# Chunk states of a two-block sequence mixer: a ring of eight chunks, the next stage's loads behind it, decay differences on ScalarE

## Chip, cores and metric

The kernel runs on 8 cores of one Trainium2 chip. The metric is the device time in microseconds of the slowest core. Each core gets all inputs and returns its own 256 of 2048 rows. The cores exchange nothing.

## Reference

Two blocks follow each other. The first (an S5 scan, a short convolution and gated output rows) is not touched. The second is a bidirectional state-space mixer with a Fourier part, then a SwiGLU. What the change touches is the state-space part:

```python
a_cs = jnp.cumsum(aq, axis=2)
a_end = a_cs[:, :, -1]
st = jnp.einsum('bcsgn,bcsgr,bcsgrp->bcgrpn', Bq, jnp.exp(a_end[:, :, None] - a_cs), xq)
...
seg = a_cs[:, :, :, None] - a_cs[:, :, None]
decay = jnp.exp(jnp.where(lower, seg, -jnp.inf))
scores = jnp.einsum('bcqgn,bcsgn->bcqsg', Cq, Bq)
y_diag = jnp.einsum('bcqsg,bcqsgr,bcsgrp->bcqgrp', scores, decay, xq)
y_off = jnp.einsum('bcqgn,bcgrpn,bcqgr->bcqgrp', Cq, h_in, jnp.exp(a_cs))
```

The sequence has 16 chunks of 128 rows and the context two more. There are 12 heads of 64 columns in 4 groups, a state of 128, and both directions. The reference walks the chunks in order. The kernel sums over chunks instead, each weighted by the decay of everything between it and the core's own rows.

## The kernel before, in words

Every core computes all columns of the second block's projections for all 18 chunks and stores them to DRAM as `s_xbc` (128 partitions, chunk, 14 tiles of 128 columns). Then `carried_states` (tiles named `st_...`) makes the two states that enter the core's own two chunks, `ssd_outputs` (tiles `so_...`) makes the outputs of these chunks, and `output_rows_and_feed_forward` (tiles `ff_...`) the rest. Each of the three is one block: all engines meet at a barrier behind it, so a stage begins on no engine before SP, too, has issued its last transfer of the stage before.

`carried_states` goes over 17 chunks i in the list `order`: the two of the context, 14 far ones, and last the second-to-last own chunk. Per chunk:

- SP loads 10 of the 14 tiles (128x1280) into `st_xc`, a ring of NX = 3 (L2381). From the fourth on it first waits until the chunk that held the place has been turned.
- TensorE turns the ten tiles into the PSUM tile `st_pst` (L2304, ten transposes). It does this for chunk i+1 ahead of the state products of chunk i.
- ScalarE copies them to `st_rows` in one operation of 128x1280 (L2444).
- GpSimd scales the rows with the weights into `st_xw` (L2462), one operation for a job. A context chunk has two jobs, every other has one.
- TensorE makes the states in `st_pss` (L2312, two banks used in turn).
- VectorE adds them to `m_hf` and `m_hb` (L2505, L2508, for the own chunk L2511 and L2515) and waits for its own result before it frees the bank.

Beside this run the decays of the own two chunks, 24 rows of heads each, in `m_decay` (every row on all partitions, 128x3072 a chunk):

- ScalarE takes the exponential of eight heads at a time into `m_grown` (L2448), six times, from i = 4.
- VectorE then replaces `m_decay` by min(decay − own column, 0), one head (128x128) an operation, six behind a chunk, 48 in all, from i = 5 (`between_rows`, L2492).
- ScalarE takes the exponential of that (L2452), six times, from i = 8.
- GpSimd multiplies half of `m_grown` by the own tiles in eight pieces (L2471), behind the chunks 9 to 16.

SP's order within the stage is written out by hand. Among the chunk loads stand those of `st_sides`, `m_dc` (decay columns), `m_decay` (L2390), the own chunks with all 14 tiles as `m_xc` (L2394), and what only the next stage reads (L2375): `m_y`, `m_skip`, two rows of output weights `m_w_raw`, and `m_gain`. `m_skip` (twice 64x6) and `m_gain` (128x6) are loaded element by element. SP waits for all of the last kind at the end of the stage. In the next stage ScalarE copies the output weights (`split`, L2530), for k from 2 on with `m_gain` as factor, and VectorE reads `m_skip` and `m_y` in `take` (L2705, L2710).

Of the kernel before, what the change touches and what calls it, by code (L numbers as in the profile page):

```python
# [9 lines left out]
ALU = mybir.AluOpType  # L10
ACT = mybir.ActivationFunctionType

P = 128
# [2312 lines left out]
def carried_states(nc, xbc, side, weights, decay_totals, hf, hb, own, ident):  # L2326
# [6 lines left out]
    NX = 3  # L2333
# [10 lines left out]
    EXP, SUB = 8, 6  # L2344
    grow_at = {4 + p: p for p in range(OWN_CH * H2 // EXP)}
    between_at = {5 + p: p for p in range(OWN_CH * H2 // SUB)}
    fall_at = {8 + (EXP * (p + 1) - 1) // SUB: p for p in range(OWN_CH * H2 // EXP)}
# [6 lines left out]
    with Mem(nc, "st") as m:  # L2354
        xc = m.sb("xc", P, NX, TS, P)
# [5 lines left out]
        sides_in, cleared, turned, kept, weighted, made, taken, link = (m.sem(n) for n in (  # L2361
            "sides_in", "cleared", "turned", "kept", "weighted", "made", "taken", "link"))
        dc_in, own_in, grow_done, fallen, between, reached = (m.sem(n) for n in (
            "dc_in", "own_in", "grow_done", "fallen", "between", "reached"))
# [3 lines left out]

        @block.sync
        def _(sp):  # L2370
            loads = [0]

            def load_own(to, of, **kw):
                loads[0] += 1
                sp.dma_start(to, of, **kw).then_inc(own_in, 16)  # L2375

            for i, c in enumerate(order):

                if i >= NX:
                    sp.wait_ge(turned, i - NX + 1)  # L2380
                sp.dma_start(xc[:, i % NX, :, :], xbc[:, c, 0:TS, :]).then_inc(loaded[i % NX], 16)  # L2381
                if i == 0:
                    sp.dma_start(sides[:, :, :].rearrange("p s t -> p (s t)"), every_partition(side.rearrange("s t -> (s t)")))\
                      .then_inc(sides_in, 16)

                if i == 2:
                    sp.dma_start(dc[:, :, :], own["decay_cols"].rearrange("c p x -> p c x")).then_inc(dc_in, 16)
                if i in (3, 5):
                    s = (i - 3) // 2
                    sp.dma_start(decay[:, s, :, :].rearrange("p h l -> p (h l)"),  # L2390
                                 every_partition(own["decay_rows"][s, :, :].rearrange("h l -> (h l)"))).then_inc(decay_in[s], 16)
                if i in (7, 8):
                    s = i - 7
                    sp.dma_start(own["xc"][:, s, :, :], xbc[:, s, :, :]).then_inc(xc_in[s], 16)  # L2394
                if i in (10, 11):
                    s = i - 10
                    at = slice(s * P, (s + 1) * P)
                    load_own(own["y"][:, s, KF:, :], own["silu_z"][:, :, at].rearrange("k p l -> p k l"))
                    load_own(own["y"][:, s, 0:KF, :], own["y_fourier"][:, :, at].rearrange("k p l -> p k l"))
                if i == 12:  # L2400
                    for g in range(2):
                        load_own(own["skip"][HD * g:HD * g + HD, :], own["d_skip"][g::2].partition_broadcast(HD),
                                 allow_slow_non_contiguous=True)
                    for k in range(2):
                        load_own(own["w_raw"][:, k, :], own["w_out"][k * P:(k + 1) * P, :])
                    load_own(own["gain"][:, :], columns(own["g_ssd"], XR), allow_slow_non_contiguous=True)

            sp.wait_ge(own_in, 16 * loads[0])

        @block.tensor  # L2410
        def _(pe):
            def turn(i):
                pe.wait_ge(loaded[i % NX], 16 * (i // NX) + 16)

                if i:
                    pe.wait_ge(kept, i)
                turn_chunk(nc, xc[:, i % NX, :, :], pst, TS, ident).then_inc(turned, 1)
# [19 lines left out]
        def _(act):  # L2437
            nc.scalar.preload_act_table(ACT.Exp)
            for i in range(len(order)):
# [4 lines left out]
                nc.scalar.activation(rows[:, i % 2, :, :], pst[:, 0:TS, :], ACT.Copy).then_inc(kept, 1)  # L2444
                if i in grow_at:
                    c, hs = heads_of(grow_at[i], EXP)
                    act.wait_ge(decay_in[c], 16)
                    nc.scalar.activation(grown[:, c, hs, :], decay[:, c, hs, :], ACT.Exp).then_inc(grow_done, 1)  # L2448
                if i in fall_at:
                    c, hs = heads_of(fall_at[i], EXP)  # L2450
                    act.wait_ge(between, EXP * (fall_at[i] + 1))
                    nc.scalar.activation(decay[:, c, hs, :], decay[:, c, hs, :], ACT.Exp).then_inc(fallen, 1)  # L2452
# [22 lines left out]
        def _(dve):  # L2475
# [9 lines left out]
            def between_rows(p):  # L2485

                c, hs = heads_of(p, SUB)
                dve.wait_ge(dc_in, 16)
                dve.wait_ge(grow_done, (SUB * (p + 1) - 1) // EXP + 1)
                for h in range(hs.start, hs.stop):  # L2490
                    at = COL_A + 32 * (h // HEADS) + h % HEADS
                    nc.vector.tensor_scalar(decay[:, c, h, :], decay[:, c, h, :], dc[:, c, at:at + 1], 0.0, ALU.subtract, ALU.min)\  # L2492
                      .then_inc(between, 1)
# [685 lines left out]
```

## Time and profile before

| | |
|---|---|
| median of 3 runs | 1873.01 us (1752.0 to 1914.92) |
| the profiled execution | 1747.63 us |
| its span (first to last instruction of the slowest core) | 1745.9 us |
| spans of the 8 cores | 1726.8 to 1745.9 us |
| busy: TensorE, VectorE, ScalarE, GpSimd | 90%, 58%, 34%, 16% of the span |
| TensorE's clock over the span, slowest core | 0.963 |
| HBM | 127 GB/s over the span |

The span is from the first to the last instruction; some 2 us of the execution's time lie around it. The stage of the change is near 1359 to 1447 us. There TensorE's busy digits in the page's 40 slices fall from 9 to 6 and DMA's rise to 7 and 5. Busy shares over the whole span say nothing on it: the stage has to be read by itself, and in it what each engine waited for. A granted clock of 1.0 is TensorE's higher level (2.4 GHz), 0.5 the lower (1.2 GHz).

### The profile page before, as it was taken

Reading aid. Unit: us, or ns where it says so; the run is one execution under the profiler, and the core shown is the slowest. Engines: PE = TensorE matmul, PEld = TensorE weight load, DVE = VectorE, ACT = ScalarE, POOL = GpSimd, SP = SyncE. Lnnn points to the kernel's source line nnn. Section 1 sums busy time; section 2 is a strip of 40 time slices with the busy share of each in tenths; the row PEclk is TensorE's granted clock in tenths of the full one; section 3 lists DMA queues with packets and bytes.
Section 4 is the critical chain, followed back from the end, with each engine's and each line's share of the span. In section 5 each row is a group of like instructions: output and inputs, shape, how many; then the busy total and the mean of one; then the engine's idle time right before and its main releaser. Section 6 shows DMA issues by size and latency. Waiting matters only on the chain. (4 is left out here: it accounts for less than half of the span.)

```text
span 1745.9 us, 21595 instructions; the slowest of 8 cores (1726.8 to 1745.9 us)
## 1 busy us (share of the span) xinstructions
PE 1575.4 (90%) x8589; PEld 1326.0 (76%) x8589; DVE 1010.0 (58%) x1552; ACT 595.0 (34%) x891; POOL 287.1 (16%) x287
## 2 busy tenths in 40 slices
PE   2999999999999997899997898999999666679997
PEld 2788876677777777788886897888888666569996
DVE  4554622156978407653442656899998288455444
ACT  4632212211111117443432772233332242343343
POOL 0111010100100004011221781111111344000000
PEclk9999999999999999999998999999999788789999
DMA  8825134254554352334423442222331751445551
GB/s 242 271 73 129 49 70 109 75 174 162 170 169 156 103 188 97 109 97 121 124 83 122 146 135 53 66 91 73 98 97 53 244 186 47 135 138 190 191 193 73
DMA packets 99651, 222.69 MB, mean 128 GB/s; under 512 B 28168, under 2 KB 52760, under 8 KB 94544
## 3 DMA queue, kind: packets, MB, share of 16 engines
q1 hardware_dynamic: 84832, 178.74, 32.2%
q0 software_dynamic: 12416, 38.38, 7.8%
q10 hardware_dynamic: 2304, 4.20, 0.6%
q8 instruction: 68, 1.11, 0.3%
q14 instruction: 31, 0.25, 0.1%
HBM read 183.53 MB, written 37.76 MB: 127 GB/s over the span
## 5 line engine op out<-in xcount | busy, mean ns | idle before, releaser
L113 PE MATMUL fc_ps<-fc_x_hi,fc_w_hi 128*128 128x512 f32 x768 | 306.0, 398 | 10.4 <-DVE fc_x_lo L126 10.4
L113 PE MATMUL fc_ps<-fc_x_hi,fc_w_lo 128*128 128x512 f32 x768 | 300.9, 392 | 0.0
L113 PE MATMUL fc_ps<-fc_x_lo,fc_w_hi 128*128 128x512 f32 x768 | 300.7, 392 | 0.0
L2226 DVE SCALAR_TENSOR_TENSOR mc_acc<-mc_ps,mc_taps,mc_acc 128x488 f32<-128x488 f32 (+2 forms) x324 | 216.5, 668 | 16.5 <-DVEq L2231 6.9
L113 PEld LDWEIGHTS fc_ps<-fc_x_hi,fc_w_hi 128*128 128x128 f32 x768 | 145.3, 189 | 68.9 <-issue 37.1
L113 PE MATMUL mc_ps<-m_h_hi,mc_w_hi 128*128 128x512 f32 (+1 forms) x480 | 172.0, 358 | 9.8 <-DVEq L2231 5.0
L113 PE MATMUL mc_ps<-m_h_lo,mc_w_hi 128*128 128x512 f32 (+1 forms) x480 | 171.0, 356 | 0.0
L113 PE MATMUL mc_ps<-m_h_hi,mc_w_lo 128*128 128x512 f32 (+1 forms) x480 | 170.7, 356 | 0.0
L113 PEld LDWEIGHTS fc_ps<-fc_x_hi,fc_w_lo 128*128 128x128 f32 x768 | 145.1, 189 | 31.1
L113 PEld LDWEIGHTS fc_ps<-fc_x_lo,fc_w_hi 128*128 128x128 f32 x768 | 145.4, 189 | 28.9
L113 PEld LDWEIGHTS mc_ps<-m_h_hi,mc_w_hi 128*128 128x128 f32 x480 | 91.4, 190 | 24.2 <-issue 5.8
L113 PE MATMUL ff_psg<-ff_h_hi,ff_wg_hi 128*128 128x256 f32 x352 | 101.2, 287 | 6.2 <-DVE ff_h_lo L126 4.3
L113 PEld LDWEIGHTS mc_ps<-m_h_lo,mc_w_hi 128*128 128x128 f32 x480 | 91.5, 191 | 12.9 <-issue 0.2
L113 PEld LDWEIGHTS mc_ps<-m_h_hi,mc_w_lo 128*128 128x128 f32 x480 | 91.4, 190 | 12.8
L113 PE MATMUL ff_psg<-ff_h_lo,ff_wg_hi 128*128 128x256 f32 x352 | 100.9, 287 | 0.0
L113 PE MATMUL ff_psg<-ff_h_hi,ff_wg_lo 128*128 128x256 f32 x352 | 100.9, 287 | 0.0
L2094 ACT ACTIVATE mc_acc<-mc_acc 128x512 f32<-128x512 f32 (+1 forms) x54 | 31.1, 577 | 164.3 <-DVE mc_acc L2226 164.3
L126 DVE TENSOR_TENSOR fc_w_lo<-m_shared,fc_w_hi 128x1024 fp32r<-128x1024 f32 x40 | 48.8, 1224 | 58.3 <-ACT fc_w_hi L612 57.5
L2285 POOL DMA_DIRECT2D s_xbc<-mc_acc x54 | 40.3, 746 | 234.1 <-ACT mc_acc L2094 221.8
L113 PEld LDWEIGHTS ff_psg<-ff_h_hi,ff_wg_hi 128*128 128x128 f32 x352 | 68.9, 196 | 7.7 <-issue 4.7
L113 PEld LDWEIGHTS ff_psg<-ff_h_lo,ff_wg_hi 128*128 128x128 f32 x352 | 69.0, 196 | 0.7
L612 ACT ACTIVATE fc_w_hi<-m_shared 128x1024 fp32r<-128x1024 f32 x40 | 42.3, 1058 | 79.4 <-PE fc_ps L113 65.5
(388 smaller groups left out, 3270.2 us busy)
## 6 DMA issues: line engine op xcount, KB each, us to landing
m_place<-in_w_ada_dram SPq DMA_DIRECT2D x24, 1024.0 KB, 7.2
m_shared<-in_w_mix_dram SPq DMA_DIRECT2D x40, 512.0 KB, 4.2
ff_wg<-in_w_gate_dram SPq DMA_DIRECT2D x22, 512.0 KB, 5.6
ff_wg<-in_w_up_dram SPq DMA_DIRECT2D x22, 512.0 KB, 6.5
ff_wd<-in_w_down_dram SPq DMA_DIRECT2D x22, 512.0 KB, 4.6
st_xc<-s_xbc SPq DMA_DIRECT2D x17, 640.0 KB, 8.8
m_x_rows<-in_w_mix_dram SPq DMA_DIRECT2D x20, 512.0 KB, 3.8
s_xbc<-mc_acc POOLq DMA_DIRECT2D x40, 256.0 KB, 2.7
```

The costliest lines, as they stand in the source:

```text
L113: mm = nc.tensor.matmul(to, left[x], right[y], start=(first and p == 0), stop=(last and p == 2))
L126: return nc.vector.tensor_tensor(lo, x, hi.bitcast(F32), ALU.subtract)
L612: nc.scalar.activation(w_hi[:, i % WS, :, :], wt[:, r % RAW, :, :], ACT.Copy).then_inc(his, 1)
L2094: nc.scalar.activation(acc[:, s % AR, 0:size], acc[:, s % AR, 0:size], ACT.Silu).then_inc(silu, 1)
L2226: last = nc.vector.scalar_tensor_tensor(out=to[:, :, lo:hi], in0=of[:, :, lo + k - half:hi + k - half], scalar=taps[:, t, k:k + 1], in1=to ...
L2285: pool.dma_start(to, of).then_inc(stored[s % AR], 16)
```

## The change

- The ring `st_ring` holds eight chunks, and chunk 16 is not loaded: it is read from the own tiles `m_xc` of the same chunk (`chunk(i)`).
- SP issues the decay rows and own tiles at other places between the chunks, and everything for the next stage after the last chunk load. It doesn't wait for these. Four semaphores that live over both stages are awaited by their readers in `ssd_outputs`, and `m_gain` there by the first copy that uses it.
- The differences go from VectorE to ScalarE as relu(column − decay), one head an operation, with the exponential of the negative behind them. Each step of eight heads is spread over two chunks: exponential and four differences, then four differences and the second exponential. They lie on chunks 3 to 14.
- A chunk is turned and copied in two parts, four tiles and six, each with a semaphore, so that the first tiles of the next chunk may be turned while ScalarE copies the rest.
- `w_hi` and `w_lo` are placed after the stage, and the own tiles lie on the other side of memory.

```diff
...
-    NX = 3
+    NX = 8
...
-    EXP, SUB = 8, 6
-    grow_at = {4 + p: p for p in range(OWN_CH * H2 // EXP)}
-    between_at = {5 + p: p for p in range(OWN_CH * H2 // SUB)}
-    fall_at = {8 + (EXP * (p + 1) - 1) // SUB: p for p in range(OWN_CH * H2 // EXP)}
+    EXP = 8
+    GROW_FROM = 3
+    grow_at = {GROW_FROM + 2 * p: p for p in range(OWN_CH * H2 // EXP)}
+    fall_at = {GROW_FROM + 2 * p + 1: p for p in range(OWN_CH * H2 // EXP)}
     reach_at = {9 + p: p for p in range(OWN_CH * SG)}
...
-        xc = m.sb("xc", P, NX, TS, P)
+        ring = m.sb("ring", P, NX, TS, P)
...
+        LAST = len(order) - 1
+        FRONT = 4
+        def chunk(i):
+            return own["xc"][:, OWN_CH - 1, 0:TS, :] if i == LAST else ring[:, i % NX, :, :]
         @block.sync
         def _(sp):
-            loads = [0]
-            def load_own(to, of, **kw):
-                loads[0] += 1
-                sp.dma_start(to, of, **kw).then_inc(own_in, 16)
-            for i, c in enumerate(order):
+            def load_decay(s):
+                sp.dma_start(decay[:, s, :, :].rearrange("p h l -> p (h l)"),
+                             every_partition(own["decay_rows"][s, :, :].rearrange("h l -> (h l)"))).then_inc(decay_in[s], 16)
+            def load_own_chunk(s):
+                sp.dma_start(own["xc"][:, s, :, :], xbc[:, s, :, :]).then_inc(xc_in[s], 16)
+            for i, c in enumerate(order[:LAST]):
                 if i >= NX:
                     sp.wait_ge(turned, i - NX + 1)
-                sp.dma_start(xc[:, i % NX, :, :], xbc[:, c, 0:TS, :]).then_inc(loaded[i % NX], 16)
+                sp.dma_start(ring[:, i % NX, :, :], xbc[:, c, 0:TS, :]).then_inc(loaded[i % NX], 16)
                 if i == 0:
                     sp.dma_start(sides[:, :, :].rearrange("p s t -> p (s t)"), every_partition(side.rearrange("s t -> (s t)")))\
                       .then_inc(sides_in, 16)
+                if i == 1:
+                    sp.dma_start(dc[:, :, :], own["decay_cols"].rearrange("c p x -> p c x")).then_inc(dc_in, 16)
                 if i == 2:
-                    sp.dma_start(dc[:, :, :], own["decay_cols"].rearrange("c p x -> p c x")).then_inc(dc_in, 16)
-                if i in (3, 5):
-                    s = (i - 3) // 2
-                    sp.dma_start(decay[:, s, :, :].rearrange("p h l -> p (h l)"),
-                                 every_partition(own["decay_rows"][s, :, :].rearrange("h l -> (h l)"))).then_inc(decay_in[s], 16)
-                if i in (7, 8):
-                    s = i - 7
-                    sp.dma_start(own["xc"][:, s, :, :], xbc[:, s, :, :]).then_inc(xc_in[s], 16)
-                if i in (10, 11):
-                    s = i - 10
-                    at = slice(s * P, (s + 1) * P)
-                    load_own(own["y"][:, s, KF:, :], own["silu_z"][:, :, at].rearrange("k p l -> p k l"))
-                    load_own(own["y"][:, s, 0:KF, :], own["y_fourier"][:, :, at].rearrange("k p l -> p k l"))
-                if i == 12:
-                    for g in range(2):
-                        load_own(own["skip"][HD * g:HD * g + HD, :], own["d_skip"][g::2].partition_broadcast(HD),
-                                 allow_slow_non_contiguous=True)
-                    for k in range(2):
-                        load_own(own["w_raw"][:, k, :], own["w_out"][k * P:(k + 1) * P, :])
-                    load_own(own["gain"][:, :], columns(own["g_ssd"], XR), allow_slow_non_contiguous=True)
-            sp.wait_ge(own_in, 16 * loads[0])
+                    load_decay(0)
+                if i == 5:
+                    load_own_chunk(0)
+                if i == 7:
+                    load_decay(1)
+                if i == 10:
+                    load_own_chunk(1)
+            for s in range(OWN_CH):
+                at = slice(s * P, (s + 1) * P)
+                sp.dma_start(own["y"][:, s, KF:, :], own["silu_z"][:, :, at].rearrange("k p l -> p k l")).then_inc(own["y_in"], 16)
+                sp.dma_start(own["y"][:, s, 0:KF, :], own["y_fourier"][:, :, at].rearrange("k p l -> p k l")).then_inc(own["y_in"], 16)
+            for k in range(2):
+                sp.dma_start(own["w_raw"][:, k, :], own["w_out"][k * P:(k + 1) * P, :]).then_inc(own["weights_in"], 16)
+            for g in range(2):
+                sp.dma_start(own["skip"][HD * g:HD * g + HD, :], own["d_skip"][g::2].partition_broadcast(HD),
+                             allow_slow_non_contiguous=True).then_inc(own["skip_in"], 16)
+            sp.dma_start(own["gain"][:, :], columns(own["g_ssd"], XR), allow_slow_non_contiguous=True).then_inc(own["gain_in"], 16)
         @block.tensor
         def _(pe):
             def turn(i):
-                pe.wait_ge(loaded[i % NX], 16 * (i // NX) + 16)
+                if i == LAST:
+                    pe.wait_ge(xc_in[OWN_CH - 1], 16)
+                else:
+                    pe.wait_ge(loaded[i % NX], 16 * (i // NX) + 16)
+                of = chunk(i)
+                if i:
+                    pe.wait_ge(front_kept, i)
+                turn_chunk(nc, of[:, 0:FRONT, :], pst[:, 0:FRONT, :], FRONT, ident)
                 if i:
                     pe.wait_ge(kept, i)
-                turn_chunk(nc, xc[:, i % NX, :, :], pst, TS, ident).then_inc(turned, 1)
+                turn_chunk(nc, of[:, FRONT:, :], pst[:, FRONT:, :], TS - FRONT, ident).then_inc(turned, 1)
             def states(j):
                 i = jobs[j][0]
...
         @block.scalar
         def _(act):
             nc.scalar.preload_act_table(ACT.Exp)
+            def distances(p, part):
+                c, hs = heads_of(p, EXP)
+                for h in range(hs.start + part * EXP // 2, hs.start + (part + 1) * EXP // 2):
+                    at = COL_A + 32 * (h // HEADS) + h % HEADS
+                    nc.scalar.activation(decay[:, c, h, :], decay[:, c, h, :], ACT.Relu, scale=-1.0, bias=dc[:, c, at:at + 1])\
+                      .then_inc(between, 1)
             for i in range(len(order)):
                 act.wait_ge(turned, i + 1)
                 if i >= 2:
                     act.wait_ge(made, last_job[i - 2] + 1)
-                nc.scalar.activation(rows[:, i % 2, :, :], pst[:, 0:TS, :], ACT.Copy).then_inc(kept, 1)
+                nc.scalar.activation(rows[:, i % 2, 0:FRONT, :], pst[:, 0:FRONT, :], ACT.Copy).then_inc(front_kept, 1)
+                nc.scalar.activation(rows[:, i % 2, FRONT:, :], pst[:, FRONT:TS, :], ACT.Copy).then_inc(kept, 1)
                 if i in grow_at:
                     c, hs = heads_of(grow_at[i], EXP)
                     act.wait_ge(decay_in[c], 16)
                     nc.scalar.activation(grown[:, c, hs, :], decay[:, c, hs, :], ACT.Exp).then_inc(grow_done, 1)
+                    act.wait_ge(dc_in, 16)
+                    act.wait_ge(grow_done, grow_at[i] + 1)
+                    distances(grow_at[i], 0)
                 if i in fall_at:
                     c, hs = heads_of(fall_at[i], EXP)
+                    distances(fall_at[i], 1)
                     act.wait_ge(between, EXP * (fall_at[i] + 1))
-                    nc.scalar.activation(decay[:, c, hs, :], decay[:, c, hs, :], ACT.Exp).then_inc(fallen, 1)
+                    nc.scalar.activation(decay[:, c, hs, :], decay[:, c, hs, :], ACT.Exp, scale=-1.0).then_inc(fallen, 1)
         @block.gpsimd
         def _(pool):
...
             def settled():
                 dve.wait_ge(link, n[0])
-            def between_rows(p):
-                c, hs = heads_of(p, SUB)
-                dve.wait_ge(dc_in, 16)
-                dve.wait_ge(grow_done, (SUB * (p + 1) - 1) // EXP + 1)
-                for h in range(hs.start, hs.stop):
-                    at = COL_A + 32 * (h // HEADS) + h % HEADS
-                    nc.vector.tensor_scalar(decay[:, c, h, :], decay[:, c, h, :], dc[:, c, at:at + 1], 0.0, ALU.subtract, ALU.min)\
-                      .then_inc(between, 1)
             then(nc.vector.memset(hf[:, :, :], 0.0))
             then(nc.vector.memset(hb[:, :, :, :], 0.0))
...
                 settled()
                 dve.sem_inc(taken, 1)
-                if i in between_at and j == last_job[i]:
-                    between_rows(between_at[i])
...
             def split(k):
                 if k >= 2:
                     act.wait_ge(w_in[k % 2], 16 * (k // 2))
+                else:
+                    act.wait_ge(own["weights_in"], 32)
+                if k == KF:
+                    act.wait_ge(own["gain_in"], 16)
                 output_weights_hi(nc, w_hi, w, gain, k).then_inc(w_his, 1)
             def root(c):
...
             def take(c):
                 dve.wait_ge(first_y, c + 1)
+                dve.wait_ge(own["skip_in"], 32)
+                dve.wait_ge(own["y_in"], 16 * 2 * OWN_CH)
...
-            w_hi, w_lo = m2.sb_r("w_hi", P, KD, D), m2.sb_r("w_lo", P, KD, D)
             w_raw, gain = m2.sb("w_raw", P, 2, D), m2.sb("gain", P, SW // P)
-            with Mem(nc, "m4") as m4:
+            y_in, weights_in, skip_in, gain_in = (m2.sem(n) for n in ("y_in", "weights_in", "skip_in", "gain_in"))
+            with Mem(nc, "m4", side="right") as m4:
...
                 carried_states(nc, d["s_xbc"], d["chunk_side"], weights, decay_totals, hf, hb, own, ident)
+                w_hi, w_lo = m2.sb_r("w_hi", P, KD, D), m2.sb_r("w_lo", P, KD, D)
                 ssd_outputs(nc, decay_totals, hf, hb, own, w_hi, w_lo, y_hi, y_lo, ident, ones)
```

How instructions stand now on SP. This is the end of SP's part of the stage before, from the load of chunk 11 on. `m_y`, `m_skip`, `m_w_raw` and `m_gain` are the next stage's:

```order
L2381 DMA st_xc<-s_xbc 128x1280
L2375 DMA m_y<-s_z 128x6x128
L2375 DMA m_y<-s_y 128x2x128
L2381 DMA st_xc<-s_xbc 128x1280
L2375 DMA m_skip<-in_d_skip_dram 64x6x1 x2
L2375 DMA m_w_raw<-in_w_out_dram 128x1024 x2
L2375 DMA m_gain<-in_g_ssd_dram 128x6x1
L2381 DMA st_xc<-s_xbc 128x1280 x4
L89 UNCONDITIONAL_BRANCH
L2584 UNCONDITIONAL_BRANCH
```

The same end after the change, again from chunk 11 on:

```order
L2389 DMA st_ring<-s_xbc 128x1280 x5
L2407 DMA m_y<-s_z 128x6x128
L2408 DMA m_y<-s_y 128x2x128
L2407 DMA m_y<-s_z 128x6x128
L2408 DMA m_y<-s_y 128x2x128
L2410 DMA m_w_raw<-in_w_out_dram 128x1024 x2
L2412 DMA m_skip<-in_d_skip_dram 64x6x1 x2
L2414 DMA m_gain<-in_g_ssd_dram 128x6x1
L89 UNCONDITIONAL_BRANCH
L2599 UNCONDITIONAL_BRANCH
```

The small and the next-stage loads moved behind all chunk loads, and chunk 16's load is gone. The decay rows and own tiles stay among the chunks.

ScalarE before, chunks 9 and 10 with the decays between (`m_grown` and `m_decay`, eight heads each):

```order
L2444 ACTIVATE st_rows<-st_pst 128x1280
L2448 ACTIVATE m_grown<-m_decay 128x1024
L2452 ACTIVATE m_decay<-m_decay 128x1024
L2444 ACTIVATE st_rows<-st_pst 128x1280
L2452 ACTIVATE m_decay<-m_decay 128x1024
```

ScalarE after, chunks 3 and 4, the first two with decay work:

```order
L2466 ACTIVATE st_rows<-st_pst 128x512
L2467 ACTIVATE st_rows<-st_pst 128x768
L2471 ACTIVATE m_grown<-m_decay 128x1024
L2458 ACTIVATE m_decay<-m_decay,m_dc 128x128 x4
L2466 ACTIVATE st_rows<-st_pst 128x512
L2467 ACTIVATE st_rows<-st_pst 128x768
L2458 ACTIVATE m_decay<-m_decay,m_dc 128x128 x4
L2479 ACTIVATE m_decay<-m_decay 128x1024
```

Each copy became two. Four differences follow the first exponential and four stand ahead of the second. This pair of chunks comes six times in a row.

## Rows read from the trace of the kernel before

**Rows 1.** SP's timeline in the chunk states: start us, us, SP's queue, line, operation, names, count

```profile
1359.05 0.33 SPq L2381 DMA_DIRECT2D st_xc<-s_xbc  x1
...
1409.25 7.72 SPq L2375 DMA_DIRECT2D m_gain<-in_g_ssd_dram  x1
1417.02 12.12 SPq L2381 DMA_DIRECT2D st_xc<-s_xbc  x4
```

**Rows 2.** VectorE's timeline, one group of differences, and the stage's end

```profile
1422.55 1.26 DVE L2492 TENSOR_SCALAR m_decay<-m_decay,m_dc 128x128 f32<-128x128 f32 x6 [0.22 <-DVE m_hb L2508]
...
1446.00 0.95 DVE L2515 TENSOR_TENSOR m_hb<-m_hb,st_pss 128x768 f32<-128x768 f32 x1
1447.95 1.76 DVE L2686 TENSOR_TENSOR m_grown<-m_grown,m_xc 128x1536 f32<-128x1536 f32 x1
```

**Rows 3.** Windows: stretch, us, busy and count of PE PEld DVE ACT POOL, PEclk, DMA, GB/s

```profile
1370.00:1380.00 10.00, 10.00 (x62) 9.96 (x61) 3.81 (x4) 3.25 (x3) 4.38 (x3) 0.85 1.02 297
1380.00:1390.00 10.00, 5.92 (x39) 4.86 (x38) 5.82 (x6) 4.83 (x5) 4.42 (x3) 1.00 0.98 285
1390.00:1400.00 10.00, 7.10 (x38) 6.81 (x39) 2.32 (x4) 3.72 (x4) 1.69 (x2) 0.66 0.96 340
1400.00:1410.00 10.00, 8.89 (x61) 7.62 (x61) 9.56 (x21) 8.06 (x8) 6.23 (x5) 1.00 1.00 318
1410.00:1420.00 10.00, 5.97 (x31) 5.01 (x29) 9.57 (x17) 3.64 (x4) 6.01 (x6) 0.83 0.18 58
```

**Rows 4.** Tiles m_decay and st_xc: their DMA issues (ns, starts) and landing times

```profile
L2390 SPq DMA_DIRECT2D m_decay<-s_decay_rows x2: 634/651/668, 1366.1 to 1375.9; - x2
...
DMA to landing us min/median/max: 13.3/13.8/14.2
...
L2381 SPq DMA_DIRECT2D st_xc<-s_xbc x1: 1998/1998/1998, 1417.0 to 1417.0; - x1
...
DMA to landing us min/median/max: 9.3/9.3/9.3
```

**Rows 5.** TensorE's timeline: transposes of a chunk (x10) and state products (x8)

```profile
1368.81 1.79 PE L2304 MATMUL st_pst<-all_ident,st_xc 128*128 128x128 f32 x10 [3.11 <-DMA st_xc<-s_xbc]
...
1381.92 1.31 PE L2304 MATMUL st_pst<-all_ident,st_xc 128*128 128x128 f32 x10 [1.44 <-DMA st_xc<-s_xbc]
...
1426.39 2.40 PE L2304 MATMUL st_pst<-all_ident,st_xc 128*128 128x128 f32 x10 [7.61 <-DMA st_xc<-s_xbc]
1428.58 2.62 PE L2312 MATMUL st_pss<-st_xw,st_rows 128*128 128x192 f32 x8
1431.04 1.26 PE L2304 MATMUL st_pst<-all_ident,st_xc 128*128 128x128 f32 x10
...
1433.71 1.28 PE L2304 MATMUL st_pst<-all_ident,st_xc 128*128 128x128 f32 x10
```

**Rows 6.** Groups of instructions, 1358 to 1452 us: busy us, mean ns, idle before them

```profile
L2462 POOL TENSOR_TENSOR st_xw<-st_rows,m_weights 128x768 f32<-128x768 f32 x19 | 28.2, 1486 | 52.5 <-ACT st_rows L2444 40.0 <-PE st_pss L2312 12.5
...
L2492 DVE TENSOR_SCALAR m_decay<-m_decay,m_dc 128x128 f32<-128x128 f32 x48 | 19.6, 476 | 1.8 <-DVE m_hb L2508 1.8
L2508 DVE SCALAR_TENSOR_TENSOR m_hf<-st_pss,st_sides,m_hf 128x768 f32<-128x768 f32 x14 | 14.2, 1011 | 17.1 <-PE st_pss L2312 16.6 <-DVE m_hb L2508 0.4
...
L2471 POOL TENSOR_TENSOR m_grown<-m_grown,m_xc 128x384 f32<-128x384 f32 x8 | 8.0, 998 | 0.0
```

**Rows 7.** Groups of ScalarE by shape, whole span: the nearest forms to the new ones

```profile
L641 ACT ACTIVATE m_shared<-fc_ps 128x512 f32<-128x512 f32 x16 | 9.6, 598 | 73.0 <-PE fc_ps L113 73.0
...
L2657 ACT ACTIVATE so_xd<-m_y 128x768 f32<-128x768 f32 x2 | 1.7, 834 | 1.1 <-DVE m_y L2710 1.1
...
L2659 ACT ACTIVATE so_sm<-so_pss,so_eps 128x128 f32<-128x128 f32 x2 | 0.7, 368 | 4.1 <-PE so_pss L2632 4.1
```

**Rows 8.** ScalarE's timeline: a copy and the exponential behind it

```profile
1398.47 1.24 ACT L2444 ACTIVATE st_rows<-st_pst 128x1280 f32<-128x1280 f32 x1 [1.06 <-PE st_pst L2304]
1399.60 1.06 ACT L2448 ACTIVATE m_grown<-m_decay 128x1024 f32<-128x1024 f32 x1
```

More of the change, by code:

```diff
@@ L2360, in carried_states @@
         pss = [m.ps(f"pss{i}", P, 2, NB) for i in range(2)]
[L2361 to L2364, printed above, removed]
+        sides_in, turned, front_kept, kept, weighted, made, taken, link = (m.sem(n) for n in (
+            "sides_in", "turned", "front_kept", "kept", "weighted", "made", "taken", "link"))
+        dc_in, grow_done, fallen, between, reached = (m.sem(n) for n in (
+            "dc_in", "grow_done", "fallen", "between", "reached"))
         decay_in, xc_in = ([m.sem(f"{n}{c}") for c in range(OWN_CH)] for n in ("decay_in", "xc_in"))
@@ L3111, in program @@
                        "silu_z": d["s_z2"], "decay_rows": d["s_decay_rows"], "decay_cols": d["s_decay_cols"],
-                       "y_fourier": d["s_y2"], "d_skip": d["d_skip_2"][0], "g_ssd": d["g_ssd_2"][0]}
+                       "y_fourier": d["s_y2"], "d_skip": d["d_skip_2"][0], "g_ssd": d["g_ssd_2"][0],
+                       "y_in": y_in, "weights_in": weights_in, "skip_in": skip_in, "gain_in": gain_in}
                 carried_states(nc, d["s_xbc"], d["chunk_side"], weights, decay_totals, hf, hb, own, ident)
+                w_hi, w_lo = m2.sb_r("w_hi", P, KD, D), m2.sb_r("w_lo", P, KD, D)
                 ssd_outputs(nc, decay_totals, hf, hb, own, w_hi, w_lo, y_hi, y_lo, ident, ones)
```

## Prediction, made before the changed kernel was run

> **What bounds the kernel now.** I read the change first: it touches one stage, the chunk states, and some waits of the next. On the timeline SP issues that stage's first load at 1359.05 and VectorE starts the next stage at 1447.95 [rows 1, 2]. So the stage holds 89 us, 5% of the span, and the whole gain or loss has to be found there; every core works alone, so what this stage saves comes off the end.
>
> Next the windows [rows 3]. The reader is to see two different limits. From 1370 to 1410 the 16 DMA engines are busy without a break (share 0.96 to 1.02) at 297, 285, 340 and 318 GB/s, 310 on the mean, while VectorE is busy for 3.8, 5.8, 2.3 and 9.6 of each 10 us. From 1410 to 1420 DMA falls to 58 GB/s though the last four chunks have not even been asked for, and VectorE is busy for 9.57 of 10 us.
>
> Why DMA stops is in SP's timeline [rows 1]: the issue of `m_gain` (768 single elements) holds SP from 1409.25 for 7.72 us, and only then, at 1417.02, are the next chunks asked for. Their landing takes 9.3 us [rows 4], so TensorE's transposes wait 7.61 us and start at 1426.39 [rows 5]. That the next stage's small loads stand between the chunks of this one is the larger fault. Behind it lies VectorE: 48 decay differences cost it 19.6 us [rows 6], so it would be late even with the chunks there.
>
> A chunk's own work is short. At the full clock one follows another on TensorE after 2.67 us (1431.04 to 1433.71); at half clock after 4.65 (1426.39 to 1431.04), with the transposes at 2.40 for 1.26 [rows 5]. GpSimd needs 1.49 a job [rows 6]. VectorE's step without differences is about 2.2 (two operations of 1.01 and, as an estimate, 0.2 for the wait on its own result) [rows 6].
>
> **The change part by part.** I follow three streams after the change and take the latest.
>
> *DMA.* Sizes from the shapes: a chunk 0.655 MB, decay rows of one own chunk 1.573, `m_xc` 0.918, `m_dc` 0.197. SP now asks for eight chunks without a wait. Chunk 1 reached TensorE at 1368.81 [rows 5]; nothing ahead of it changes. From there, at 310 GB/s: `m_dc`, chunk 2, decay 0 and chunk 3 are 3.08 MB, 9.9 us, chunk 3 at 1378.7. Chunks 4 and 5, `m_xc` 0, chunks 6 and 7, decay 1 and chunk 8 are 5.77 MB, 18.6 us, chunk 8 at 1397.3. Chunks 9 and 10, `m_xc` 1 and 11 to 15 are 5.51 MB, 17.8 us, chunk 15 at 1415.1. Chunk 16 costs nothing: its data is `m_xc` 1, long in. At 285 or 340 GB/s chunk 15 lands at 1419 or 1411. The decay rows were 13.3 and 14.2 us under way [rows 4], among other loads, so they may weigh more than their bytes; I leave that to the range.
>
> *ScalarE.* Nothing here shows the new operations; the nearest rows bound them [rows 7]. The front copy (512 columns from PSUM) is 0.60, the rest (768) 0.83. Neighbours overlap by about 0.1: the 1.24 us copy at 1398.47 is followed at 1399.60 [rows 8]. A distance, 128 columns with a column as bias, is 0.368 by the nearest row, so 0.27 from start to start, four in 1.2 us. The exponential, the same form as before, is 1.05 [rows 8]. With about 0.05 for the wait on its own result, a chunk of 3 to 14 costs 0.60 + 0.83 + 1.05 + 1.2 − 0.2 + 0.05 = 3.5 us. Bounds: 3.2 if a distance takes 0.2, 4.0 if each takes the full 0.368. All of these lie above TensorE's 2.67, so ScalarE sets the pace over twelve chunks. It starts chunk 3 at about 1380.0, could take chunk 8 at 1397.5, and gets it from DMA later: chunk 8 lands at 1397.3 and is turned at half clock, 2.40 us, since TensorE will have stood for some microseconds. Copy 8 starts at 1399.8, copy 15 after seven more steps at 1424.3.
>
> Here a rule of the skill stands against the change. The trace: six differences on VectorE take 1.26 us when it is undisturbed [rows 2], but 476 ns each on the mean of all 48 [rows 6]. The Trainium skill, page "ScalarE: Activation LUTs", section "Rules for kernel authors", says to use VectorE, not ScalarE, for relu, min and add. By it the differences stay, at 2.2 + 1.26 = 3.4 us a chunk at best, which is no better than 3.5; by the measured mean it is 2.2 + 2.9 = 5.1 us and the move pays. I go by the mean.
>
> *Split of the transposes.* TensorE may turn four tiles while the rest is copied. With ScalarE as the pace this hides nothing more until the end, and the extra start of a copy (0.60 + 0.83 − 0.1 against 1.24) is in the sum. Worth zero, between −1 and +1 us.
>
> *Tail.* Copy 15 at 1424.3, both parts done 1425.6; six transposes 0.9, copy 16 1.35, GpSimd 1.6, states 1.6, and VectorE's multiply and add 2.0 bring 1433.1. The next stage began 1.0 us after the last add (1446.95 to 1447.95 [rows 2]): 1434.1.
>
> *Loads behind the ring.* `m_y` (1.05 MB), `m_w_raw` (1.05 MB), then `m_skip` and `m_gain`. They are no longer awaited at the stage's end but SP still must issue them before the common barrier. 1415.1 + 6.8 is 1422 for the big ones; the small ones then. In the next stage they are wanted much later: the first output weights some 6 us after its start, `m_gain` behind these, `m_skip` and `m_y` after about 26 us. New waits there cost nothing. If SP's issue is late, they delay the start of all engines; that is the third case.
>
> *The rest.* Own `y_in`, `weights_in`, `skip_in` and `gain_in` and the moved tiles change no work. The order of the SP queue otherwise stays, and GpSimd's 2.5 us a chunk (1.49 + 1.0 [rows 6]) stays under 3.5.
>
> **Sum.** 1447.95 − 1434.1 = 13.8 us less. The profiled execution took 1747.63 us (span 1745.9), so 1733.8, rounded 1734. The median of the runs shown is 1873.01, their spread 1752.0 to 1914.92, and the profiled one agrees with the lowest; my number stands against 1747.63, not against the median.
>
> **Rivals.**
> *DMA paces (20%).* Distances run under the copies' shadow cheaper than I think, or DMA is slow at chunk 8 only. For: DMA was the limit for 40 us [rows 3]. Against: 3.2 is my lowest ScalarE step, above 2.67. Chunk 15 at 1415.1, turned and copied 1417.7, tail 8.5: 1426.2. Gain 21.7, 1726; at 340 GB/s 1722.
>
> *SP holds the barrier (15%).* For it: the issue of `m_gain` alone held SP for 7.72 us [rows 1], and the small loads left DMA near idle for 10 us [rows 3]. If these come one after the other behind the last large load, 1422 + 7.7 + 10 = 1440 and all engines wait for SP until then; the next stage starts at 1441, a gain of 7: 1741. Against it: SP has a lead, since chunk 15 may be asked for as soon as chunk 7 is turned, and the two times overlapped before.
>
> *The change does not do what it says (5%).* Chunks land together rather than in order, since more are outstanding, and the early ones come late; DMA-bound starts then eat what the tail gives: within 4 us of before, 1746.
>
> *Slower: TensorE at half clock (5%).* With eight chunks in hand the pace is ScalarE's 3.5, so TensorE, with 2.6 us of work, stands 0.9 in each step. A stand of 7.6 us did lower its clock (2.40 for ten transposes), one of 1.44 did not (1.31) [rows 5]. If the small ones do, TensorE's step is 4.65 and it is the bound: turned 3 at 1380, copy 15 at 1380 + 12 × 4.65 = 1435.8, tail 1.3 + 8.5 + 3.5 for half clock, 1449.1: 1.2 us slower, 1749. It decides from a step of about 4.6 us.
>
> **How the numbers follow.** My forecast has 55%, with 1729 to 1739 of its own: the ScalarE step of 3.2 gives −2.1, one of 4.0 gives +3.5, and DMA at chunk 8 another ±2. The range goes to 1721 for the case of DMA pace and to 1750 for the slower one with the spread of a run, so it holds all cases but their own tails. 2% (35 us) is about what a measurement of this kernel can tell from no change. Faster by over that would need a stage of 54 us, less than DMA needs for its bytes (16 chunks and the decay and own tiles, 15.7 MB, 51 us, and the tail): 2%. Slower by over that: 2%, for a wait nobody sees here. Same: 96%.
>
> **What would show it.** Right: no DMA pause before the last chunk (the windows at 300 GB/s until about 1415 and chunk 15 in at 1415 ± 4); ScalarE busy without large gaps from chunk 9 to 14, 3.5 us a chunk; VectorE's 48 differences gone and its idle time waiting for `st_pss`; next stage 74 to 76 us after the first load. Wrong: a distance over 0.4 us, transposes at 2.4 us throughout, SP's `m_gain` issue ending after the last addition, or a new wait in the next stage for `m_w_raw`, `m_skip` or `m_y`.

## The result, and the profile after

The changed kernel takes 1736.17 us (median of 42 runs, 1730.79 to 1900.78) where the kernel before takes 1748.20 (42 runs on the same chips, 1741.47 to 1914.92). The ratio is 0.9944 with a 95% interval of 0.9926 to 0.9962: a gain of 0.6%, 10 us, well inside 2%. The profiled execution took 1733.43 us (span 1731.7, core 3), against 1747.63 before. In some runs the cores of one die or of both run at a lower clock for the whole run: the ratios leave these out, and where it fell on a profile the stage is read from the undisturbed cores alone.

Of the stages behind the projections only the chunk states changed. On the median of the cores the stage behind it took 45.2 us before and 45.4 after, the last one 244.6 and 245.2. I measure the stage from VectorE's clearing of `m_hb` to its first operation of the next stage: 85.2 us before on the median of the eight cores, 74.9 after. The prediction's own sign, the time from SP's first load to that operation, is 78.4 us on core 3, where it had named 74 to 76.

The windows of the slowest core, as [rows 3] (columns: PE, PEld, DVE, ACT, POOL busy and count, PEclk, DMA share, GB/s):

```profile
1370.00:1380.00 10.00, 5.88 (x38) 5.13 (x36) 3.82 (x4) 1.66 (x3) 4.66 (x4) 0.99 0.99 272
1380.00:1390.00 10.00, 9.08 (x53) 8.48 (x54) 3.89 (x4) 7.39 (x16) 2.95 (x2) 0.84 1.02 327
1390.00:1400.00 10.00, 5.95 (x39) 4.94 (x38) 5.83 (x6) 9.74 (x21) 4.42 (x3) 1.00 0.99 275
1400.00:1410.00 10.00, 8.03 (x48) 7.49 (x49) 3.89 (x4) 6.53 (x13) 3.32 (x3) 0.83 1.00 370
1410.00:1420.00 10.00, 7.98 (x54) 6.85 (x52) 5.58 (x6) 9.84 (x23) 6.87 (x6) 1.00 0.98 270
1420.00:1430.00 10.00, 8.21 (x54) 7.15 (x54) 5.40 (x7) 8.91 (x18) 6.92 (x7) 1.00 0.16 29
```

DMA no longer pauses from 1410 to 1420 (270 GB/s where [rows 3] have 58), and VectorE is at 5.6 us of 10 where it was at 9.6. ScalarE now has the busiest stretches. SP's timeline, for [rows 1], shows the next stage's loads behind the last chunk:

```profile
1382.48 13.01 SPq L2389 DMA_DIRECT2D st_ring<-s_xbc  x5
1395.53 1.27 SPq L2407 DMA_DIRECT2D m_y<-s_z  x1
1396.84 11.60 SPq L2408 DMA_DIRECT2D m_y<-s_y  x1
...
1418.22 0.60 SPq L2414 DMA_DIRECT2D m_gain<-in_g_ssd_dram  x1
```

The issue of `m_gain` ends at 1418.8, 19 us before the next stage begins, and the issue of one `m_y` piece that held SP for 11.60 us delayed nobody, since all chunks had been asked for. The tile's view of `m_decay`, for [rows 4], and the load that SP issued last in the ring (at 1395.2):

```profile
L2379 SPq DMA_DIRECT2D m_decay<-s_decay_rows x2: 617/700/783, 1361.9 to 1367.9; - x2
...
DMA to landing us min/median/max: 16.5/23.4/30.2
```

```profile
st_ring<-s_xbc SPq DMA_DIRECT2D x1, 640.0 KB, 20.5
```

So the decay rows are in at 1378.4 and 1398.1, and chunk 15 at 1415.7. TensorE's timeline, for [rows 5]:

```profile
1400.91 2.40 PE L2304 MATMUL st_pst<-all_ident,st_ring 128*128 128x128 f32 x10 [3.51 <-DMA st_ring<-s_xbc]
...
1407.67 1.33 PE L2304 MATMUL st_pst<-all_ident,st_ring 128*128 128x128 f32 x10
1409.72 1.54 PE L2312 MATMUL st_pss<-st_xw,st_rows 128*128 128x192 f32 x8 [0.72 <-issue]
```

TensorE waits for DMA twice for over 3 us, for chunk 3 (3.71 us, until 1380.05) and for chunk 8 (3.51, until 1400.91), each time behind a load of decay rows. After chunk 8 it never waits for data again. That wait differs from core to core: ScalarE's copy of chunk 8 stood still before it for 3.38 us here and for 0 to 5.4 us on the eight cores, while none of them waited for more than 0.5 us ahead of any of the copies 9 to 15. ScalarE's timeline from chunk 8 on:

```profile
1403.34 0.60 ACT L2466 ACTIVATE st_rows<-st_pst 128x512 f32<-128x512 f32 x1 [3.38 <-PE st_pst L2304]
...
1410.30 0.57 ACT L2466 ACTIVATE st_rows<-st_pst 128x512 f32<-128x512 f32 x1
1410.77 0.79 ACT L2467 ACTIVATE st_rows<-st_pst 128x768 f32<-128x768 f32 x1
1411.46 1.27 ACT L2458 ACTIVATE m_decay<-m_decay,m_dc 128x128 f32<-128x128 f32 x4
1412.77 1.06 ACT L2479 ACTIVATE m_decay<-m_decay 128x1024 f32<-128x1024 f32 x1
1413.73 0.58 ACT L2466 ACTIVATE st_rows<-st_pst 128x512 f32<-128x512 f32 x1
```

From 1410.30 to 1413.73 is one chunk: 3.43 us; the other kind of chunk takes 3.51 (1406.79 to 1410.30). The groups of the stage, for [rows 6], and VectorE's end, for [rows 2]:

```profile
L2458 ACT ACTIVATE m_decay<-m_decay,m_dc 128x128 f32<-128x128 f32 x48 | 15.3, 391 | 0.6
L2525 DVE SCALAR_TENSOR_TENSOR m_hf<-st_pss,st_sides,m_hf 128x768 f32<-128x768 f32 x14 | 14.3, 1018 | 29.5 <-PE st_pss L2312 29.5
```

```profile
1435.56 0.95 DVE L2532 TENSOR_TENSOR m_hb<-m_hb,st_pss 128x768 f32<-128x768 f32 x1
...
1437.54 1.76 DVE L2705 TENSOR_TENSOR m_grown<-m_grown,m_xc 128x1536 f32<-128x1536 f32 x1
```

VectorE's idle time before its sums rose from 17.1 us to 29.5, all of it for `st_pss`: it waits instead of being waited for.

### The profile page after: what moved, and what is told of

Same layout as the page of the kernel before. It is cut to its first block and busy times, and to the rows that moved or that the text cites. A ratio compares the mean times of both kernels' runs of the same rounds, so it can differ in the third digit from the quotient of the medians.

```text
span 1731.7 us, 21611 instructions; the slowest of 8 cores (1711.2 to 1731.7 us)
## 1 busy us (share of the span) xinstructions
PE 1571.4 (91%) x8589; PEld 1320.9 (76%) x8589; DVE 991.2 (57%) x1504; ACT 609.5 (35%) x956; POOL 287.0 (17%) x287
```

## The experiments

A microsecond is 0.06% of the time, so most ratios can't tell one version from the next. The stage's length on the cores, read from one profiled execution of each kernel, can. It differs within a pair: of the cores 0/1, 2/3, 4/5 and 6/7 one enters the stage mostly 6 to 9 us after the other, each counted from its own first instruction. "Late" and "early" are the means over these two kinds of core. Where no ratio stands, the runs gave none.

| kernel | late | early | ratio to before |
|---|---|---|---|
| before | 86.4 | 84.7 | |
| after | 76.4 | 71.4 | 0.9944 [0.9926, 0.9962] |
| a0 after again | 76.4 | 72.6 | 0.9984 [0.9808, 1.0159] |
| e1 loads behind, rest as before | 81.2 | 80.8 | |
| e3 all but the loads behind | 85.6 | 82.2 | |
| e2b all but the differences on ScalarE | 84.2 | 77.8 | 0.9957 [0.9903, 1.001] |
| e4 ring of three | 75.4 | 69.3 | 0.9898 [0.9793, 1.0002] |
| e5 one copy | 77.2 | 70.6 | 0.9848 [0.9725, 0.9972] |
| e6 last chunk loaded | 76.0 | 71.2 | 0.9901 [0.9865, 0.9938] |
| e8 half of the differences left out | 75.0 | 70.4 | 0.9838 [0.9715, 0.9961] |
| e9 differences on both engines, one copy | 75.2 | 69.4 | 0.9892 [0.9763, 1.0021] |
| f1 chunks first | 75.3 | 72.9 | 0.9884 [0.9835, 0.9932] |
| f2 f1 and e9 | 72.1 | 68.6 | 0.9919 [0.9866, 0.9971] |

a0, the changed kernel once more, differs by 1.2 us on the early cores and by nothing on the late. Its means are over two cores each, and single cores lie further apart: in the changed kernel the late ones took 75.8 to 77.1 us and the early ones 68.1 to 73.9, in a0 the late ones 75.4 and 77.4. I read nothing from a difference of about 1 us on the late cores or 2 us on the early ones.

> The changed kernel once more, as the standard for its neighbours. Stage of the chunk states, from the memset of m_hb to the first VectorE operation of the next stage, median of the cores: 85.2 us before, 74.9 after in the profiles read so far. Expected here 75 and a ratio to the kernel before of 0.994.

**e1: of the kernel before only the next stage's loads are moved behind the last chunk, with their waits at the readers.**

```diff
-                if i in (10, 11):
...
-            sp.wait_ge(own_in, 16 * loads[0])
+            for s in range(OWN_CH):
+                sp.dma_start(own["y"][:, s, KF:, :], ...).then_inc(own["y_in"], 16)
...
```

> The kernel before with one part of the change: the next stage's loads stand behind all chunk loads and are awaited by their readers; ring of three and differences on VectorE stay. Theory (the small loads hold SP and DMA for 10 us, but VectorE with its 19.6 us of differences is close behind and takes the place of that wait): stage 80 to 82 us, ratio 0.997. Rival (the stall is the whole loss): stage 75, ratio 0.994. Rival (VectorE was the only bound): stage 85, ratio 1.000.

Measured: 81.2 and 80.8, 5 and 4 us less than before. TensorE's wait of 7.61 us late in the stage is gone: on the four cores that the means are taken over, none for DMA is over 1.2 us from 1395 us on, while earlier ones reach 4.81. Two windows of core 7 show what is late next, VectorE with its differences:

```profile
1400.00:1410.00 10.00, 6.61 (x48) 5.88 (x46) 9.78 (x14) 5.64 (x5) 8.76 (x7) 1.00 0.72 213
1410.00:1420.00 10.00, 9.38 (x54) 8.72 (x54) 9.35 (x21) 4.49 (x4) 4.92 (x5) 0.83 0.80 256
```

**e3: the changed kernel with these loads back between the chunks, at i = 10, 11 and 12.**

> The changed kernel with the next stage's loads back between the chunks (m_y behind 10 and 11, the rest behind 12), still awaited only by their readers. Theory (they hold up the DMA itself, about 7 us of bytes and up to 10 us of near idleness, whatever SP's lead): chunk 15 lands near 1432 in place of 1416, stage 79 to 82. Rival (only SP's waiting was the harm; a ring of eight lets SP run ahead and hides it): stage 75 to 76.

Measured: 85.6 and 82.2. This one edit gives nearly the whole gain back, more than the 79 to 82 expected. Core 6, windows, TensorE's timeline and SP's:

```profile
1400.00:1410.00 10.00, 6.68 (x36) 6.30 (x36) 4.29 (x5) 7.94 (x15) 6.04 (x6) 0.83 0.16 44
1410.00:1420.00 10.00, 3.08 (x13) 3.08 (x14) 0.00 (x0) 0.64 (x2) 0.00 (x0) 0.58 0.80 303
```

```profile
1416.92 2.40 PE L2304 MATMUL st_pst<-all_ident,st_ring 128*128 128x128 f32 x10 [9.97 <-DMA st_ring<-s_xbc]
```

```profile
1400.28 6.10 SPq L2415 DMA_DIRECT2D m_gain<-in_g_ssd_dram  x1
1406.43 4.63 SPq L2389 DMA_DIRECT2D st_ring<-s_xbc  x3
```

The wait of 9.97 us is for chunk 13. DMA moved 44 GB/s for 10 us, and VectorE had nothing at all to do in the next 10. SP's lead was gone by then, since the issue of an `m_y` piece had held it for 18.51 us from 1369.13 on and that of `m_gain` for 6.10. But the late issue is not all of it: chunk 13 was asked for at 1406.43, and from 1406 to 1410 DMA moved less than 1 GB/s. What stood ahead of it in the queue were the last of the next stage's loads. So in [rows 3], too, the 58 GB/s were not a matter of the late issue alone.

No run moves the single-element loads without the two large ones, `m_y` and `m_w_raw`. The landing times of the kernel before, on its core 4, show what each took: chunk 12 was in at 1412.4, the second half of `m_skip` at 1419.5, `m_w_raw` at 1422.6, `m_gain` at 1424.8 and chunk 13 at 1426.4. Of these 13.9 us the single-element loads (6 KB in all) took 9.2 and the 1.05 MB of `m_w_raw` 3.1.

**e2 and e2b: the changed kernel with the differences back on VectorE, six behind a chunk, and ScalarE's exponentials at their old places.**

```diff
-                    distances(grow_at[i], 0)
...
+                if i in between_at and j == last_job[i]:
+                    between_rows(between_at[i])
```

> The changed kernel with the 48 differences back on VectorE, six behind a chunk, and the exponentials at their old places. Theory (on VectorE a difference costs 0.48 us on the mean while GpSimd works): VectorE needs 5.1 us a chunk over eight chunks against ScalarE's 3.47, stage 79 to 81, ratio 0.997. Rival (the rule to keep such operations on VectorE; 1.26 us for six when undisturbed, 3.4 us a chunk): stage 74 to 76, ratio 0.994, no loss or a small gain against the changed kernel.

Nothing is read from e2, whose cores took 76.4 to 86.6 us in the stage. e2b is the same kernel once more.

> The changed kernel with the differences back on VectorE, taken again beside other neighbours. Theory: 79 to 83 us on the later core of a pair against 76.4, VectorE without a pause from chunk 6 on. Rival: 76 or less, the differences were no bound.

Measured: 84.2 and 77.8, so ScalarE's part is worth 8 and 6 us once the loads are away. Group and windows of core 0:

```profile
L2515 DVE TENSOR_SCALAR m_decay<-m_decay,m_dc 128x128 f32<-128x128 f32 x48 | 19.0, 463 | 1.7 <-DVE m_hb L2531 1.7
```

```profile
1410.00:1420.00 10.00, 6.86 (x50) 6.14 (x48) 9.56 (x16) 6.67 (x9) 7.32 (x6) 1.00 0.98 286
1420.00:1430.00 10.00, 6.93 (x36) 6.29 (x36) 9.56 (x17) 4.60 (x8) 4.91 (x4) 0.83 0.27 78
```

A difference costs VectorE 463 ns on the mean and ScalarE 391, some 295 from start to start. Together e1, e2b and e3 show two bounds one behind the other. From before, the loads alone take 5 and 4 us off, everything but the loads 1 and 3, everything but ScalarE's part 2 and 7, and the whole 10 and 13.

**e4, e5, e6: three parts undone singly.** e4 has `NX = 3`; e5 turns and copies a chunk in one piece; e6 loads chunk 16 like the others.

```diff
-    NX = 8
+    NX = 3
...
-                turn_chunk(nc, of[:, FRONT:, :], pst[:, FRONT:, :], TS - FRONT, ident).then_inc(turned, 1)
+                turn_chunk(nc, of, pst, TS, ident).then_inc(turned, 1)
...
-            return own["xc"][:, OWN_CH - 1, 0:TS, :] if i == LAST else ring[:, i % NX, :, :]
+            return ring[:, i % NX, :, :]
```

> The changed kernel with a ring of three chunks in place of eight. Stage of the chunk states (memset of m_hb to the next stage's first VectorE operation, median of cores) is 75 us for the changed kernel. Theory (up to chunk 8 DMA is the limit whatever the ring, and after it ScalarE's 3.47 us a chunk leaves three loads 10 us to land, just enough for the 8 us a load takes among others): stage 76 to 78. Rival (the depth of the ring is what made the gain): stage 82 or more.

> The changed kernel with one turn of ten tiles and one copy of 1280 columns a chunk, as before. Theory (ScalarE sets the pace, the split hides nothing and costs 0.15 to 0.2 us a chunk): stage 73.5 to 75, 1 us less than the changed kernel. Rival (the split shortens the way from copy to copy): stage 77, as each chunk from 8 on takes 0.3 us more.

> The changed kernel with chunk 16 loaded into the ring again in place of being read from the own tiles: 0.655 MB more, behind chunk 15. Theory (chunk 15 lands 12 us ahead of its copy, so chunk 16 is in long before it is wanted, and the next stage's loads come 2 us later with time in hand): stage 76 us on the later core of a pair and 71 to 72 on the earlier one, as in the changed kernel. Rival (DMA bounds the stage as a whole, by its bytes): 2 us more on both.

Measured: −1.0 and −2.1 for the ring of three, +0.8 and −0.8 for one copy, −0.4 and −0.2 for the loaded chunk. All three parts are worth nothing that the spread lets see, and that the ring of eight might be the real cause falls: three places lose nothing. Whether a transfer comes in time is set here by the order in the queue.

**e8: is ScalarE's step the pace?** The four differences ahead of each second exponential, half of all, are left out, and that exponential takes its input times zero.

```diff
-                    distances(fall_at[i], 1)
-                    act.wait_ge(between, EXP * (fall_at[i] + 1))
+                    act.wait_ge(between, EXP // 2 * (fall_at[i] + 1))
```

> The changed kernel without 24 of its 48 differences: those ahead of the second exponential are left out, and that exponential takes its input times zero. Only the load on ScalarE differs. Theory (ScalarE is the pace behind chunk 8): its step falls from 3.47 to 2.9 on the mean, seven steps, stage 70 to 72. Rival (DMA or TensorE is the pace there): stage 75 as in the changed kernel.

Measured: the pair of chunks takes 3.52 + 2.23 us instead of 3.50 + 3.43, but the stage only falls by 1.4 and 1.0. ScalarE's timeline on core 2, the starts of a short chunk's copy and the next:

```profile
1418.47 0.57 ACT L2466 ACTIVATE st_rows<-st_pst 128x512 f32<-128x512 f32 x1
...
1420.70 0.60 ACT L2466 ACTIVATE st_rows<-st_pst 128x512 f32<-128x512 f32 x1
```

From copy 8 to copy 15 there are 2.9 us less. The last chunk gives 1.1 of it back (its copy now waits 2.06 us for TensorE). What else is missing lies in when chunk 8 comes, which differs from core to core. So ScalarE paces the part behind chunk 8. When that part begins is set by DMA where a core waits for chunk 8.

**e9: every second group of eight differences on VectorE, and one copy,** so that both engines carry half.

> A version meant to be faster: one copy a chunk, and the differences shared, groups of eight heads in turn on VectorE (decay minus column, min 0) and on ScalarE, each exponential on a chunk of its own. Theory: ScalarE's step is 2.75 on the mean and TensorE's 2.67, so the chunks from 8 on take 2.8 in place of 3.47; VectorE has room (2.2 and eight differences every second chunk at most). Stage 69 to 71, ratio to the kernel before 0.990 to 0.992. Rival (VectorE and GpSimd disturb each other as before): stage 75, ratio 0.994.

Measured: 75.2 and 69.4, 1 and 2 us less, no more than the spread. The late cores missed the 69 to 71 expected. The steps became 3.46, 3.38, 2.7 and 2.9 to 3.0 (core 2), a mean of 3.1 where I had expected 2.75.

**f1: decay rows 0 behind chunk 4, decay rows 1 and own tiles 0 behind chunk 9,** so that chunks come first; the decay work moves by one chunk.

```diff
-    GROW_FROM = 3
+    GROW_FROM = 4
...
-                if i == 2:
+                if i == 4:
                     load_decay(0)
```

> The changed kernel with the decay rows and own tiles asked for later: decay rows 0 behind chunk 4 (not 2), decay rows 1 and own tiles 0 behind chunk 9 (not 7 and 5), and the decay work on chunks 4 to 15. Theory (what ScalarE waits for are chunk 3 and chunk 8, each behind 1.6 MB of decay rows; behind chunk 8 DMA has 12 us in hand): chunk 5 is copied 4 us earlier, no wait at chunk 8, stage 69 to 70 us on the later core of a pair (76.4 in the changed kernel) and 67 to 69 on the earlier one (71.4); time ratio to the kernel before 0.988 to 0.992. Rival (DMA as a whole is the bound): stage as in the changed kernel.

Measured: 75.3 and 72.9, which is 1.1 less and 1.5 more, both within the spread. The expectation of 69 to 70 and 67 to 69 failed. The waits only moved; core 1, TensorE's timeline, now chunks 5 and 10:

```profile
1383.35 2.39 PE L2304 MATMUL st_pst<-all_ident,st_ring 128*128 128x128 f32 x10 [3.06 <-DMA st_ring<-s_xbc]
...
1403.99 2.40 PE L2304 MATMUL st_pst<-all_ident,st_ring 128*128 128x128 f32 x10 [3.35 <-DMA st_ring<-s_xbc]
```

Copy 15 is 2.5 us earlier in the stage, but decay work now lies on chunk 15 as well and holds the last copy up by 1.2.

**f2: f1's order with e9's division.**

> The same order of loads, with one copy a chunk and the differences shared between VectorE and ScalarE in groups of eight heads. Theory: with the waits for chunks 3 and 8 gone, ScalarE's step counts from chunk 4 on, 3.1 in place of 3.47, until DMA's chunk 15 limits: stage 66 to 68 on the later core of a pair, ratio 0.986 to 0.990. Rival (nothing more to be had, the stage is then bound by DMA alone): as the run with the order alone.

Measured: 72.1 and 68.6, 4.3 and 2.8 us less than the changed kernel. The late cores did not reach the 66 to 68 that I expected, but it is the shortest stage of all. In the time its ratio, 0.9919 [0.9866, 0.9971], can't be told from the changed kernel's 0.9944 (lowest runs 1730.95 and 1730.79), so that it beats it overall is not shown. Its two groups of differences on core 3:

```profile
L2519 DVE TENSOR_SCALAR m_decay<-m_decay,m_dc 128x128 f32<-128x128 f32 x24 | 8.2, 414 | 0.7 <-DVE m_hb L2535 0.7
L2454 ACT ACTIVATE m_decay<-m_decay,m_dc 128x128 f32<-128x128 f32 x24 | 7.6, 390 | 0.3
```

## Why the prediction was right or wrong

The sign, the place and the two bounds held. The size was 13.8 us for 10 to 14 (10 by the ratio, 12 by the medians, 14.2 between the two profiled executions; the stage on late cores 10.0). The predicted 1734 stands 2 us from the measured median. By its own steps:

- **"That the next stage's small loads stand between the chunks of this one is the larger fault."** Held, and understated: alone it gives 4 to 5 us (e1), and kept it costs 9 to 11 (e3). I had put SP's issue in front, but the queue behind it stands still as well. That the single elements are the costly part of these loads is read from landing times, not from a run.
- **"Behind it lies VectorE."** Held: it is what binds e1 and e2b. The rule of the Trainium skill, page "ScalarE: Activation LUTs", section "Rules for kernel authors", does not give the shorter stage here: with all differences on VectorE it is 6 to 8 us longer. Undisturbed, a difference is cheaper on VectorE (1.26 us for six, [rows 2], against 1.27 for four on ScalarE). The shortest stage, f2, has half of them on each engine.
- **ScalarE's step, 3.5 us.** Measured 3.43 and 3.51; a distance 0.29 from start to start for my 0.27, the parts of the copy 0.58 and 0.80.
- **The rate of 310 GB/s, which put chunk 3 at 1378.7 and chunk 8 at 1397.3.** This is the term that was mis-sized. They came at 1380.1 and 1400.9. From chunk 3 to chunk 8 my 5.77 MB took 20.9 us, 277 GB/s, and from there to chunk 15 5.51 MB took 14.8, 372 GB/s. I had allowed 2 us either way for chunk 8; it was 3.6. The mean was right at the end (chunk 15 at 1415.7 for 1415.1) and wrong at chunk 8, which is where it counted. The error was to take one mean of 310 over the whole stretch. The kernel before had shown it: from chunk 1's landing at 1368.8 to chunk 7's at 1395.3 it moved 7.27 MB, 274 GB/s.

  I had also written that decay rows may weigh more than their bytes. On core 3 they seem to: each load of them (a row of 12 KB onto 128 partitions, 1.57 MB) landed 6.0 to 6.4 us behind the load ahead, some 250 GB/s, and the last chunks of 0.655 MB every 1.6 to 1.8 us, some 400. But it is not their shape. The chunks 6, 7 and 8, in the same stretch, stood 2.6, 3.0 and 2.7 us apart, 220 to 255 GB/s. And on core 0 the first decay rows landed at 1365.0, 3.7 us behind chunk 2 (1361.3), some 425 GB/s:

```profile
L2379 SPq DMA_DIRECT2D m_decay<-s_decay_rows x2: 432/566/700, 1354.2 to 1358.5; - x2
...
DMA to landing us min/median/max: 10.8/17.3/23.8
```

  On all four early cores the first rows took 3.7 to 4.1 us, on all four late ones 5.9 to 6.1. What is slow is the stretch on the late cores; why is left open below.
- **What followed from it.** Copy 8 started at 1403.3 for 1399.8, copy 15 at 1427.6 for 1424.3, the next stage at 1437.5 for 1434.1: one error of 3.5 us, carried through. The tail behind copy 15 was 9.9 us for my 9.8. That the profiled time agrees with the sum all the same (1733.43 for 1733.8) is chance: the next stage begins 10.4 us earlier (1447.95 to 1437.54), and the other 3.8 of the 14.2 between the two executions lie behind it, where no work was changed. Most of them are in the last stage, which took 251.2 us on the slowest core before, for 244.6 on the median, and 247.8 after.
- **"ScalarE sets the pace over twelve chunks."** True on all cores of the eight from chunk 8 on (e8). On core 3 the steps from chunk 3 to chunk 7 are ScalarE's too, 3.4 to 3.5 us, but then it stands 3.4 us for chunk 8, so DMA sets when the second part begins. Only on cores 0 and 1 did ScalarE not wait for chunk 8.
- **Split, ring and last chunk at nothing.** Held (e4, e5, e6).
- **The rivals.** SP was done with `m_gain` 19 us early. TensorE's stands of 0.72 us behind chunk 8 left its transposes at 1.33 to 1.40 us; the two for DMA, 3.5 to 3.7 us, were each followed by ten at half clock, 2.40 us. A pace of DMA throughout is ruled out by 0 us of waiting after chunk 8. No wait in the next stage was new.

What stays open: why the late core of a pair gains 3 us less than the early one from the same change, and why its first 40 us of loads are slower. That the two cores take bandwidth from each other is a guess from the windows below. An experiment that starts both cores together, or runs one alone, wasn't made.

## What to carry to other kernels

Loads of single elements belong behind every large load that someone waits for, in the queue and not only in SP's time: a ring of eight did not hide them (e3). Where a stage has two bounds one behind the other, undo each alone before either is called worthless; here the parts gave 5, and 1 us alone, and 10 together. When the sum goes by a stream's mean rate, work out the rate up to the transfer at which the next engine takes over. When a load looks slow, compare it with its neighbours in the same stretch, and with the same load on another core, before its shape is blamed.

## What was not expected of the hardware

The two cores of a pair are not alike in this stage. Counted from its own first instruction, core 0 enters it at 1352.8 us and core 1 at 1361.9. Their windows with the same numbers, core 0 and then core 1 of the changed kernel:

```profile
1365.00:1375.00 10.00, 9.41 (x68) 8.81 (x66) 5.49 (x7) 6.87 (x15) 4.88 (x4) 1.00 1.02 365
```

```profile
1365.00:1375.00 10.00, 6.94 (x52) 6.19 (x51) 1.91 (x2) 2.60 (x4) 5.57 (x4) 1.00 0.90 258
```

The early one moves 365 GB/s in its window and the late one 258, and the late ones' stage is 5 us longer (76.4 against 71.4). The slowest core of the changed kernel is a late one, so the gain that counts is the smaller. Before, the two kinds differed by 1.7 us. The times of two cores have no common origin in the traces, so whether these windows are the same 10 us is not shown.

The Trainium skill, page "HBM Reference", section "Specifications (TRN2)", says that the two cores of a domain share its bandwidth, some 358 GB/s each with both streaming and about 425 alone. The traces fit this in part: core 0's decay rows came at some 425 GB/s, but the late core's 258, with its DMA engines busy for 0.90 of the window, is well under the share.
